# Ten of twelve feed-forward down projections as Strassen block products on one core

## The diff under test

In ten of the twelve down stages (all but `mlp1.down3` and `mlp2.down3`) two slabs are taken as a pair (chunks n and n+4), the quarter's 1024 inputs are cut into two halves, and the 512 tokens into two halves of 256. The 2 x 2 x 2 block product of the pair is computed from seven block products by Strassen's scheme, in the variant that accumulates partial sums in PSUM. Each product has 4 input blocks of 3 matmuls with 256 columns. GpSimd forms four sums of weight halves in place in `w_raw` and `t`; ScalarE and VectorE split each of the seven forms (128 x 512) into high and low; VectorE takes each product's 128 x 256 partial sum from PSUM into the residual. The split forms lie in four half slots of the old weight buffers. In the up stages the hidden chunks also come in pairs, and VectorE forms the four sums of activation blocks; scaling and rectifying became one VectorE instruction and the squaring went to ScalarE. The loops over slabs in these stages are unrolled further, and the two stages `mlp3.down2` and `mlp3.down3` run as one. Cut to its core:

```diff
+RUNS = [["mlp1.down0"], ["mlp1.down1"], ["mlp1.down2"], ["mlp2.down0"], ["mlp2.down1"], ["mlp2.down2"],
+        ["mlp3.down0"], ["mlp3.down1"], ["mlp3.down2", "mlp3.down3"]]
+PRODS = 7
+HALVES = 4
+class Run:
+    def __init__(self, stages):
+        self.stages = stages
+        self.first = FIRST[stages[0]]
+        self.pairs = len(stages) * KC // 2
+        self.n = self.pairs * PRODS
+        self.last = self.first + 2 * self.pairs
+        self.exits = self.last < NSLAB
+        self.quarter = [int(stages[p // (KC // 2)][-1]) for p in range(self.pairs)]
+    def half(self, g):
+        return (2 * (self.first % 2) + g) % HALVES
...
+SUM_OF = {2: 3, 3: 1, 4: 2, 5: 4}
+T2_, T1_, N3_, N4_, B21_, B22_, B11_ = range(PRODS)
+MOVING = [B11_, B21_, T2_, T1_, N3_, B22_, N4_]
...
+        PBANK = [[t[:, 0:L // 2] for t in SC], [t[:, 0:L // 2] for t in TR]]
+        BANK_OF = [0, 2, 0, 1, 0, 1, 0]
...
+        def half_slot(t, h, n=1):
+            return t[:, h // 2, h % 2 * L:(h % 2 + n) * L]
+        def form_src(r, g):
+            p, j = divmod(g, PRODS)
+            a_, b_ = (r.first + 2 * p) % RAW, (r.first + 2 * p + 1) % RAW
+            lo_, hi_ = slice(0, L), slice(L, D)
+            return [raw[:, a_, lo_], raw[:, a_, hi_], raw[:, a_, lo_], T[:], raw[:, b_, lo_], raw[:, a_, hi_], raw[:, b_, hi_]][j]
...
+            def released(n):
+                of = pair_slab(n)
+                if of is None:
+                    sp.wait_ge(s_lo, ORD[n] + 1)
+                else:
+                    r, p, second = of
+                    sp.wait_ge(s_flo, r.forms + PRODS * p + 6 + second)
...
+            def products(r):
+                for g in range(r.n):
+                    p, j = divmod(g, PRODS)
+                    q = r.quarter[p]
+                    if g % (PRODS * KC // 2) == 0:
+                        pe.wait_ge(s_hid, hid_at[0] + hid_seen(q))
+                    pe.wait_ge(s_flo, r.forms + g + 1)
+                    if j == 0:
+                        if r.prods or p >= 2:
+                            pe.wait_ge(s_ev, r.prods + PRODS * max(p - 1, 0))
+                    elif j in (2, 4, 5, 6):
+                        pe.wait_ge(s_ev, r.prods + PRODS * p + (j - 1 if j != 4 else 3))
+                    out, h = PBANK[p % 2][BANK_OF[j]], r.half(g)
+                    wh, wl = half_slot(WH, h), half_slot(WL, h)
+                    xh, xl = hid_hi(q, MOVING[j]), hid_lo(q, MOVING[j])
+                    fresh = j in (0, 1, 3)
+                    for k in range(KC // 2):
+                        w = slice(k * P, (k + 1) * P)
+                        nc.tensor.matmul(out, wh[:, w], xh[:, k, :], start=fresh and k == 0, stop=False, skip_group_check=True)
+                        nc.tensor.matmul(out, wh[:, w], xl[:, k, :], start=False, stop=False, skip_group_check=True)
+                        last = nc.tensor.matmul(out, wl[:, w], xh[:, k, :], start=False, stop=(k == KC // 2 - 1), skip_group_check=True)
+                    last.then_inc(s_prod, 1)
...
+            def form_hi(r, g, n=1):
+                p, j = divmod(g, PRODS)
+                h = r.half(g)
+                if j in SUM_OF:
+                    act.wait_ge(s_wsum, r.sums + 4 * p + SUM_OF[j])
+                else:
+                    m = r.first + 2 * p + (j == 6)
+                    act.wait_ge(s_raw[m % RAW], raw_count(m))
+                src = form_src(r, g) if n == 1 else raw[:, (r.first + 2 * p) % RAW, :]
+                nc.scalar.activation(half_slot(WH, h, n), src, ACT.Copy).then_inc(s_fhi, n)
...
+            def forms_hi(r):
+                for g in range(r.n):
+                    act.wait_ge(s_prod, r.prods + g + 1)
+                    if g + HALVES < r.n:
+                        form_hi(r, g + HALVES)
+                    elif r.exits:
+                        exit_hi(r, g + HALVES - r.n)
...
+            def hid_square(t, sl):
+                act.wait_ge(s_evac, sl.done())
+                nc.scalar.activation(t, t, ACT.Square).then_inc(s_hsq, 1)
+                act.wait_ge(s_hsq, c.up(s_hsq))
             def mlp(name, next_gain, squares=False):
-                buf = (AH, QH)
                 for part in ("up0", "up1", "down0", "up2", "down1", "up3", "down2", "down3"):
-                    q = int(part[-1])
-                    up = part[:-1] == "up"
-                    for sl in slabs(act, c, f"{name}.{part}", {s_t: 4} if up else {}, peel=int(part == "up0")):
+                    q, stage_name = int(part[-1]), f"{name}.{part}"
+                    up, paired = part[:-1] == "up", f"{name}.down{q}" in RUN_OF
+                    if not up and paired:
+                        if RUN_OF[stage_name].stages[0] == stage_name:
+                            forms_hi(RUN_OF[stage_name])
+                        continue
+                    for sl in slabs(act, c, stage_name, {}, peel=2):
+                        i = sl.idx // 2
                         split_hi(sl)
                         if part == "up0" and sl.idx == 0:
                             root(RB[:], AUX[:])
                         if up:
-                            act.wait_ge(s_t, c.up(s_t))
-                            hi(row(buf[q % 2], sl.chunk()), T2[:])
+                            t = (T2, SQ)[sl.idx % 2][:]
+                            hid_square(t, sl)
+                            if not paired:
+                                hi(H3H[:, sl.idx, :], t)
+                            elif sl.idx % 2 == 0:
+                                hi(hid_hi(q, B11_)[:, i, :], T2[:, 0:L // 2], -1.0)
+                            else:
+                                hi(HB_HI[q % 2][:, B21_:B22_ + 1, i, :], TSQ[:, 2:4, :], -1.0)
+                                act.wait_ge(s_hsum, c.up(s_hsum))
+                                hi(HB_HI[q % 2][:, 0:4, i, :], APS[:])
...
+            def form_lo(r, g, n=1):
+                h = r.half(g)
+                dve.wait_ge(s_fhi, r.forms + g + n)
+                src = form_src(r, g) if n == 1 else raw[:, (r.first + 2 * (g // PRODS)) % RAW, :]
+                TT(half_slot(WL, h, n), src, f32(half_slot(WH, h, n)), ALU.subtract).then_inc(s_flo, n)
...
+            def added(r, g):
+                p, j = divmod(g, PRODS)
+                dve.wait_ge(s_prod, r.prods + g + 1)
+                dve.wait_ge(s_ev, r.prods + g)
+                bank = PBANK[p % 2][BANK_OF[j]]
+                n, half, op = ((0, 0, ALU.subtract), (0, 0, ALU.subtract), (0, 1, ALU.subtract), (1, 1, ALU.add),
+                               (1, 1, ALU.add), (0, 1, ALU.subtract), (1, 0, ALU.add))[j]
+                out = R[:, p % (KC // 2) + n * KC // 2, half * L // 2:(half + 1) * L // 2]
+                TT(out, out, bank, op).then_inc(s_ev, 1)
+            def adds(r, left=None):
+                for g in range(r.n):
+                    added(r, g)
+                    if 0 < g <= r.n - HALVES:
+                        form_lo(r, g + HALVES - 1)
+                    elif r.exits and g == r.n - 3:
+                        exit_lo(r, 0)
+                        exit_lo(r, 1)
+                    elif r.exits and g == r.n - 1:
+                        exit_lo(r, 2)
+                        exit_lo(r, 3)
+                    if g == 1 and left is not None:
+                        left()
...
+                left = None
                 for part in ("up0", "up1", "down0", "up2", "down1", "up3", "down2", "down3"):
-                    q = int(part[-1])
-                    up = part[:-1] == "up"
+                    q, stage_name = int(part[-1]), f"{name}.{part}"
+                    up, paired = part[:-1] == "up", f"{name}.down{q}" in RUN_OF
                     last = q == QUARTERS - 1
-                    for sl in slabs(dve, c, f"{name}.{part}", {s_t: 4, s_h: 4, s_hid: 4} if up else {s_h: 4 * len(next_gain), s_x: 4 * len(next_gain)} if last else {}, peel=2 if last and not up and next_gain else int(part == "up0")):
+                    if not up and paired:
+                        if RUN_OF[stage_name].stages[0] == stage_name:
+                            adds(RUN_OF[stage_name], left)
+                            left = None
+                        continue
+                    for sl in slabs(dve, c, stage_name, {}, peel=2):
                         dve.wait_ge(s_used, sl.done())
-                        n = sl.chunk()
+                        n, i = sl.idx, sl.idx // 2
                         if up:
                             first = part == "up0" and sl.idx == 0
                             if first:
                                 split_lo(sl)
                                 inv_rms(RB[:], AUX[:])
-                            TT(T[:], LIN[sl.at % 2][:], RB[:], ALU.mult).then_inc(s_evac, 1)
-                            dve.wait_ge(s_evac, sl.done())
-
-                            STT(out=T2[:], in0=T[:], scalar=0.0, in1=T[:], op0=ALU.max, op1=ALU.mult).then_inc(s_t, 1)
+                            t = (T2, SQ)[sl.idx % 2][:]
```

(232 more changed lines are left out.)

13 lines of the change are left out of this document (7 added, 6 removed).

## The program it belongs to

```python
D_MODEL, SEQ, D_FF = 1024, 512, 4 * 1024
def sqrelu_mlp(h, w1, w2):          # mlp1 and mlp2; mlp3 is the same on its own weights
    a = jnp.square(jax.nn.relu(h @ w1))
    return a @ w2
...
h = h + sqrelu_mlp(rmsnorm(h, mlp_norm[i]), mlp_w1[i], mlp_w2[i])
```

## The kernel as it stood

| what | value |
| --- | --- |
| time, median of 3 runs (lowest to highest) | 2277.89 us (2273.85 to 2283.39) |
| profiled execution: span | 2273.7 us |
| PE (matmul) busy | 2239.4 us, 98% |
| DVE (VectorE) busy | 1412.4 us, 62% |
| ACT (ScalarE) busy | 904.6 us, 40% |
| POOL (GpSimd) busy | 219.0 us, 10% |
| chain that ended last, by engine | PE 69%, DVE 3%, ACT 1% |
| granted TensorE clock, mean | 0.998 of full speed |

### Profiler output for the unedited kernel

The page is one execution under the profiler, slowest core; times in us unless marked ns, Lnnn a source line. Parts: engine busy times, 40 slices in busy tenths (PEclk is TensorE's granted clock), DMA queues, the critical chain, the costliest instruction groups (busy, mean ns, idle before and its releaser), DMA issues.

```text
span 2273.7 us, 29366 instructions
## 1 busy us (share of the span) xinstructions
PE 2239.4 (98%) x10578; PEld 1865.1 (82%) x10578; DVE 1412.4 (62%) x2130; ACT 904.6 (40%) x1371; POOL 219.0 (10%) x170
## 2 busy tenths in 40 slices
PE   6999999999999999999999999999999999999999
PEld 5898788888788888888887788888888888888887
DVE  8965654454888876453447858884456667645443
ACT  4233322222477743222246736653344543322221
POOL 7402200000300040000020000002001004000000
PEclk9999999999999999999999999999999999999999
DMA  5583222222222222323232221124222123222232
GB/s 189 109 224 113 93 98 96 96 99 93 95 66 66 73 78 93 101 93 101 94 98 78 84 93 65 56 75 147 94 92 84 65 85 101 93 96 99 93 101 83
DMA packets 80132, 218.92 MB, mean 96 GB/s; under 512 B 18592, under 2 KB 28064, under 8 KB 79520
## 3 DMA queue, kind: packets, MB, share of 16 engines
q1 hardware_dynamic: 73568, 212.11, 28.5%
q10 hardware_dynamic: 6464, 5.47, 0.7%
HBM read 206.93 MB, written 6.29 MB: 94 GB/s over the span
## 4 chain that ended last, share of the span: by engine, by line
PE 69%; DVE 3%; ACT 1%; issue 0%; DVEq 0%; ACTq 0%
PE lin L511 20%; PE lin L512 20%; PE lin L513 20%; PE tr L751 1%; PE sc L921 1%; PE tr L793 0%; PE tr L792 0%; PE sc L738 0%; PE sc L922 0%; PE sc L923 0%; PE sc L739 0%; DVE w_lo L1540 0%; DVE x_lo L1555 0%; PE tr L764 0%; PE tr L763 0%
## 5 line engine op out<-in xcount | busy, mean ns | idle before, releaser
L1061 ACT ACTIVATE w_hi<-w_raw 128x1024 fp32r<-128x1024 f32 x349 | 370.1, 1060 | 1007.4 <-PE lin L513 993.6
L511 PE MATMUL lin<-x_hi,w_hi 128*128 128x512 f32 x1472 | 580.8, 395 | 3.8 <-DVE w_lo L1540 2.1
L513 PE MATMUL lin<-x_hi,w_lo 128*128 128x512 f32 x1472 | 573.4, 390 | 0.0
L512 PE MATMUL lin<-x_lo,w_hi 128*128 128x512 f32 x1472 | 573.0, 389 | 0.0
L1540 DVE TENSOR_TENSOR w_lo<-w_raw,w_hi 128x1024 fp32r<-128x1024 f32 x349 | 441.3, 1264 | 80.4 <-ACT w_hi L1061 78.6
L511 PEld LDWEIGHTS lin<-x_hi,w_hi 128*128 128x128 f32 x1472 | 276.4, 188 | 67.0 <-DVE w_lo L1540 4.2
L513 PEld LDWEIGHTS lin<-x_hi,w_lo 128*128 128x128 f32 x1472 | 276.3, 188 | 57.9
L512 PEld LDWEIGHTS lin<-x_lo,w_hi 128*128 128x128 f32 x1472 | 276.5, 188 | 57.0 <-issue 1.2
L511 PE MATMUL lin<-q_hi,w_hi 128*128 128x512 f32 x640 | 249.1, 389 | 0.3 <-DVE w_lo L1540 0.3
L512 PE MATMUL lin<-q_lo,w_hi 128*128 128x512 f32 x640 | 249.0, 389 | 0.0
L513 PE MATMUL lin<-q_hi,w_lo 128*128 128x512 f32 x640 | 249.0, 389 | 0.0
(11 more groups left out here) (473 smaller groups left out, 2784.8 us busy)
## 6 DMA issues: line engine op xcount, KB each, us to landing
w_raw<-w SPq DMA_DIRECT2D x353, 512.0 KB, 3.2
w_raw<-w_mem SPq DMA_DIRECT2D x16, 512.0 KB, 4.4
ssm_mt<-ssm_kp SPq DMA_DIRECT2D x64, 64.0 KB, 2.7
ssm_u<-x_a SPq DMA_DIRECT2D x1, 2048.0 KB, 10.8
kv_scratch<-mem_stage SPq DMA_DIRECT2D x8, 256.0 KB, 4.6
z_b<-z_scratch SPq DMA_DIRECT2D x4, 512.0 KB, 5.0
resid<-x_b SPq DMA_DIRECT2D x1, 2048.0 KB, 12.3
out<-resid SPq DMA_DIRECT2D x8, 256.0 KB, 2.1
```

Source lines behind the costliest of these rows:

```text
L511: nc.tensor.matmul(out, wh[:, w], xh[:, k, 0:cols], start=(k == 0), stop=False)
L512: nc.tensor.matmul(out, wh[:, w], xl[:, k, 0:cols], start=False, stop=False)
L513: last = nc.tensor.matmul(out, wl[:, w], xh[:, k, 0:cols], start=False, stop=(k == KC - 1))
L1061: nc.scalar.activation(WH[:, b, :], raw[:, r, :], ACT.Copy).then_inc(s_hi, 1)
```

## Timing with the edit

Change in run time: +0.81%.

| | before | after |
| --- | --- | --- |
| time, median of 4 runs each | 2277.63 us (2273.85 to 2283.39) | 2297.03 us (2295.15 to 2298.78) |
| ratio to before, 95% interval | | 1.0081 (1.0062 to 1.0100): 0.81% slower, small but clear of the noise |
| profiled execution: span | 2273.7 us | 2294.8 us |
| PE busy | 2239.4 us | 2230.2 us |
| DVE busy | 1412.4 us | 1695.8 us |

The first view is the page's groups after the change (count, busy us, mean ns, idle before and its releaser). They answer to the earlier trace rows: `L1205` is ScalarE's split of a form, `L1735` VectorE's part of it, `L804` the first of three matmuls of a product.

The account below looks back on a forecast made before the run. TensorE, 98% busy, was taken to bound the kernel where the change acts. 2278 - 36 (saving) + 20 (entries) = 2262 us, with some 10 us for partial slowing of VectorE 2273 us; range 2245 to 2310.

Parts of the forecast that it names:

- the likeliest case: Whole kernel: 2262 us from saving and entry loss, brought to 2273 us by some 10 us for partial slowing of VectorE.
- the direction: Whole kernel: chances of 0.36 for faster, 0.36 for no change and 0.28 for slower.
- The saving: TensorE in the paired down stages: 84 matmuls at 0.119 us replace 48 at 0.227, 36 us less over 40 pairs.
- The entry: Start of nine runs: some 4.5 us of VectorE work delays product 0's addition; about 2 us lost per run, 20 in all.
- VectorE slowed by GpSimd: Inside the runs: GpSimd working beside VectorE lengthens its work; a split took up to 1995 ns against 1225.
- partial slowing: VectorE: some 10 us added to 2262 us, giving 2273.
- its strongest case for a slower kernel: VectorE beside GpSimd at 1.6 times, 1.68 us per product over 280 products: 70 us more, near 2330; slower overall 0.28.

## Looking back

### Why the prediction was wrong

The forecast was 2273 us, the likeliest case a little faster; the kernel took 2297.03, 0.81% slower than 2277.63 (interval 0.62% to 1.00%). The range of 2245 to 2310 us held the time, the direction failed.

**The main cause of the slowdown is the entry of each run of products.** VectorE must finish the last hidden chunk of the up stage before its first addition to the residual, and product 2 needs the bank that this addition empties. A run here is the chain of products of one down stage (once of two), a product is twelve matmuls, and nine runs begin behind an up stage. In the trace the wait stops TensorE nine times, seven times by 3.78 us and twice by 1.77, 30.0 us in all, and behind the seven long gaps the granted clock is at 0.50 for a while. With the last chunk's sums and their high and low parts moved behind the run at six of nine entries, and nothing else changed, the kernel took 2262.73 us: 34.3 us less than with the change as it is, and 0.61% less than before it (interval 0.37% to 0.84%). The six runs fell from an average of 46.8 us to 41.1.

**The saving was right in mechanism and a little too large.** It was put at 36 us: 84 matmuls of 0.119 us for 48 of 0.227 in 40 pairs. Undisturbed products start matmuls 0.12 us apart; 3360 of them are 403.2 us against 435.2 us for the ten stages before, so 32.0 us. The 4 us between are mostly rounding: 10.9 less 10.0 us a pair was taken as 0.9, while 48 x 0.2267 less 84 x 0.12 is 0.8. The reading behind it holds: the distance of two starts, not the 0.28 or 0.39 us in a matmul's row, is what a matmul costs.

**The entry was the step that failed.** It was named, with the right chain, and sized at 2 us for each run, 20 us in all, from some 4.5 us of VectorE work ahead of the first addition. That work took 5.9 us (940.76 to 946.66 in the run shown). Without GpSimd's weight sums the seven long entries lose 1.9 us each and the nine together 15.0, so the estimate fits VectorE working alone. It left out two things. First, GpSimd's sums for the second pair fall on the same microseconds: two VectorE sums of 256 columns took 1.37 us each there, 0.42 elsewhere. That makes 3.78 us of 1.9. The Trainium skill, on the page "SBUF — State Buffer", section "Who interferes with whom", says that a VectorE instruction with two inputs in SBUF contends with a GpSimd instruction that reads SBUF, and calls the ports that the two share an exclusive lock; the trace agrees, each of the two sums ending about 0.3 us after the GpSimd instruction beside it. Second, the clock: behind 3.8 us of idle TensorE it was granted at 0.50, and matmuls of 256 columns started 0.213 us apart instead of 0.12. With the long gaps filled by 30 matmuls whose result is overwritten, and the two short ones by 14, the clock stayed at 1.00 and the kernel took 2282.65 us, 14.4 less. On the page "TensorE: Matmul & The Clock Gate", Part 1, the Trainium skill gives the levels as 1.2 and 2.4 GHz; the rows' 0.50 and 1.00 agree. So the term was about 30 us for the gaps and 12 to 14 for the clock, where 20 stood.

**VectorE slowed by GpSimd was the right cause, but priced in the wrong place.** The forecast had two terms for it inside the runs: some 10 us for partial slowing, without a working, and, as its strongest case for a slower kernel, 70 us with VectorE at 1.6 times its time through all 280 products. The 10 us came out: with the clock kept full the small waits were 9.9 us over all runs, and without GpSimd's sums 0.07 us a run; as no step led to the figure, that is luck in part. The 70 us did not. The split of a form was stretched about as much as assumed, 1104 ns on average with GpSimd's sums and 707 without (both with a few rows of double width). But the estimate applied the slow factor to all of VectorE's work, and the additions of a product to the residual, which read one input from PSUM, kept 413 ns. So VectorE was busy 30.7 us of 34 in the middle of a run, and TensorE passed on with small waits only. With GpSimd's sums left out the runs took 36.5 us less in all, 15.0 of it in the gaps and some 12 in the clock behind them: most of the price stood at the entries, where the forecast had put none of it.

**The sum**: 32.0 us saved, 30.0 lost in the gaps, 22.3 lost to the lower clock and small waits: 20.3 us slower by these terms and 19.4 by the medians.

**Contention moves rather than goes.** When GpSimd's sums at the entry waited for the first addition, the two VectorE sums fell to 0.42 us, but the next piece of VectorE's work grew from 1.22 to 2.31 us and opened a gap of 1.76 us at product 4. The idle time at such an entry went from 3.78 to 3.53 us only; split into two shorter gaps it left the clock at full, and the kernel took 2281.01 us.

What stays open: the three entries that were not reordered (two behind an up stage without sums, one whose double run needs the chunk halfway) were not tried, and which operand makes each of the small waits in the middle of a run was not separated, though they go when GpSimd's sums do.

### What to carry to other kernels

When a scheme trades matrix work for element work, price the handover of stages apart from the steady state: here the matmuls alone were 32 us cheaper with VectorE 90% busy beside them, and one in-order queue at nine handovers gave back more than that. Work that is not needed until the next stage should stand behind the first additions that free a bank, not ahead of them; the reordering alone turned 0.81% slower into 0.61% faster. A gap has a second price, the clock behind it, and a GpSimd instruction moved out of the way of one VectorE instruction lands on another.

### What the runs showed of the hardware that was not expected

- VectorE's sum over 256 columns with both inputs in SBUF took 0.42 us alone and 1.37 us beside a GpSimd sum; a 1024-column low part 1.22 and 2.31 us.
- One gap of 3.78 us was followed by a granted clock of 0.50 for 2.7 us in the run shown, and all seven such gaps were followed by the lower level; the single gaps of 1.77 us were not, and gaps of 1.9 and 1.6 us beyond the usual distance, with 2.8 us of matmuls between them, left it at 1.00 too.
- At the lower clock matmuls of 256 columns started 0.213 us apart, and at the full one 0.12.
